# The last residual add moved from VectorE to adding DMAs, with an early store of the stream

### Which function is being tuned?

```python
def second_block(x, meta_tokens, ...):
    h = jnp.concatenate([meta, x], axis=1)
    mix = mixer(rms_norm(h, pre_mix_norm), w_in, ..., w_out)
    h = h + rms_norm(mix, post_mix_norm)
    ff = swiglu_2(rms_norm(h, pre_ffn_norm), w_gate, w_up, w_down)
    h = h + rms_norm(ff, post_ffn_norm)
    return h[:, N_META:, :]

def rms_norm(x, g):
    y = x * lax.rsqrt(jnp.mean(x * x, axis=-1, keepdims=True) + RMS_EPS)
    return y * g
```

### What was edited?

SyncE stores all of `h` into the output in one DMA of 2 MB in the middle of the second block's feed-forward; it waits until `h` has its last value before the final norm (`post_done` at 3 x `DT`). At the end VectorE only scales the tiles of `acc`, in place. GpSimd starts four DMAs of 512 KB, one after every second tile, that add `acc` to the output in memory. SyncE waits for these four, and no longer for a store. `post_done` is no longer counted up in the last norm.

```diff
@@ SyncE
         for u in range(ADDED[0] + 2, N_UNITS):
             load(u, u % 2, N_ADDED)
-        for n in range(4):
-            sync.wait_ge(post_done, 3 * DT + 2 * n + 2)
-            sync.dma_start(out.rearrange("p (a b) -> p a b", a=DT)[:, 2 * n:2 * n + 2, :],
-                           h[:, 2 * n:2 * n + 2, META:FULL]).then_inc(stored, 16)
-        sync.wait_ge(stored, 16 * 4)
+            if u == START["ffn_2"][0] + 12:
+                sync.wait_ge(post_done, 3 * DT)
+                sync.dma_start(out.rearrange("p (a b) -> p a b", a=DT), h[:, :, META:FULL]).then_inc(stored, 16)
+        sync.wait_ge(out_added, 16 * 4)
@@ GpSimd
+        pool.wait_ge(stored, 16)
+        for n in range(4):
+            pool.wait_ge(norm_scaled, scaled(7) + 2 * n + 2)
+            pool.dma_start(out.rearrange("p (a b) -> p a b", a=DT)[:, 2 * n:2 * n + 2, :],
+                           acc[:, 2 * n:2 * n + 2, :], accum_op=ALU.add).then_inc(out_added, 16)
@@ VectorE
         ffn("_2", 1)
-        norm_add(7, 3, "post_ffn2")
+        dve.wait_ge(std_ready, 2 * 7 + 2)
+        for k in range(DT):
+            stt(acc[:, k, :], acc[:, k, :], g_col("post_ffn2", k), std[:, 0:SEQ], ALU.mult, ALU.mult)\
+                .then_inc(norm_scaled, 1)
```

More of the change, by code:

```diff
@@ L310, in build @@
     stored = sem("stored")
+    out_added = sem("out_added")
     sq_done = sem("sq_done")
```

### What does the profiler show before the change?

One profiled execution on the slowest core, in us unless ns is written; L12 is line 12 of the kernel. 1 busy time (PEld: TensorE's weight loads), 2 busy tenths in 40 slices (PEclk: granted clock), 3 DMA queues, 4 the chain that ended last, 5 costly groups with the idle time before them and its releaser, 6 DMA issues.

```text
span 1897.9 us, 24462 instructions
## 1 busy us (share of the span) xinstructions
PE 1847.1 (97%) x9796; PEld 1581.4 (83%) x9796; DVE 1115.2 (59%) x1423; ACT 730.8 (39%) x868; POOL 32.6 (2%) x32
## 2 busy tenths in 40 slices
PE   9999999999999999999999999999999899999996
PEld 8898988789898888988788888887997688888885
DVE  6567566653636547356565554547688665454546
ACT  5676666433322333233432222224445642222222
POOL 2000000010000000000000000000000000000000
PEclk9999999999999999999999999999999899999998
DMA  5021111132122221112513222222467212222221
GB/s 180 24 70 64 44 45 45 45 122 85 61 89 77 88 99 66 67 67 79 191 45 111 88 100 99 88 95 82 112 178 190 99 45 93 106 88 91 108 89 45
DMA packets 24769, 168.96 MB, mean 89 GB/s; under 512 B 2688, under 2 KB 2944, under 8 KB 5248
## 3 DMA queue, kind: packets, MB, share of 16 engines
q1 hardware_dynamic: 23120, 156.51, 23.2%
q0 software_dynamic: 1584, 11.54, 3.0%
HBM read 154.40 MB, written 2.10 MB: 82 GB/s over the span
## 4 chain that ended last, share of the span: by engine, by line
PE 88%; DVE 5%; ACT 3%; issue 2%; DMA 1%; SPq 0%; DVEq 0%; ACTq 0%; POOL 0%; POOLq 0%
PE psum L531 27%; PE psum L533 27%; PE psum L532 27%; ACT w_hi L968 1%; PE psum L640 1%; PE psum L691 1%; PE psum L611 1%; PE psum L686 1%; DMA w_raw<-in_units 1%; DVE normed L1429 1%; DVE h L1456 1%; DVE w_lo L1423 1%; PE psum L593 0%; DVE normed L1473 0%; DVE acc L1596 0%
## 5 line engine op out<-in xcount | busy, mean ns | idle before, releaser
L531 PE MATMUL psum<-X_hi,w_hi 128*128 128x512 f32 (+1 forms) x1632 | 587.5, 360 | 2.7 <-DVE w_lo L1423 1.9
L532 PE MATMUL psum<-X_lo,w_hi 128*128 128x512 f32 (+1 forms) x1632 | 581.4, 356 | 0.0
L533 PE MATMUL psum<-X_hi,w_lo 128*128 128x512 f32 (+1 forms) x1632 | 581.3, 356 | 0.0
L968 ACT ACTIVATE w_hi<-w_raw 128x2048 fp32r<-128x2048 f32 x134 | 255.8, 1909 | 370.6 <-PE psum L533 363.5
L1423 DVE TENSOR_TENSOR w_lo<-w_raw,w_hi 128x2048 fp32r<-128x2048 f32 x123 | 281.6, 2290 | 135.2 <-ACT w_hi L968 135.2
L531 PEld LDWEIGHTS psum<-X_hi,w_hi 128*128 128x128 f32 x1632 | 306.6, 188 | 51.0 <-issue 4.2
L532 PEld LDWEIGHTS psum<-X_lo,w_hi 128*128 128x128 f32 x1632 | 307.0, 188 | 46.0 <-issue 2.4
L533 PEld LDWEIGHTS psum<-X_hi,w_lo 128*128 128x128 f32 x1632 | 306.6, 188 | 44.0
L1596 DVE TENSOR_TENSOR acc<-acc,psum 128x512 f32<-128x512 f32 x216 | 141.6, 683 | 58.9 <-PE psum L533 58.4
L533 PE MATMUL psum<-M_hi,w_lo 128*128 128x512 f32 x352 | 136.9, 389 | 0.0
L531 PE MATMUL psum<-M_hi,w_hi 128*128 128x512 f32 x352 | 136.9, 389 | 0.0
(11 more groups left out here) (288 smaller groups left out, 2631.0 us busy)
## 6 DMA issues: line engine op xcount, KB each, us to landing
w_raw<-in_units SPq DMA_DIRECT2D x140, 1024.0 KB, 4.8
w_lo<-w_raw POOLq DMA_DIRECT2D x11, 1024.0 KB, 6.9
h<-in_xfm SPq DMA_DIRECT2D x4, 528.0 KB, 6.5
h<-in_xfm SPq DMA_DIRECT2D x1, 2112.0 KB, 7.4
decay<-in_dec SPq DMA_DIRECT2D x4, 512.0 KB, 4.2
out<-h SPq DMA_DIRECT2D x4, 512.0 KB, 2.8
rot<-in_consts SPq DMA_DIRECT2D x1, 528.0 KB, 12.4
acc<-in_consts SPq DMA_DIRECT2D x1, 448.0 KB, 10.4
```

Of the source, the lines that this page charges most:

```text
L531: nc.tensor.matmul(dst, w2[0], x2[0], start=first, stop=False, skip_group_check=True)
L532: nc.tensor.matmul(dst, w2[0], x2[1], start=False, stop=False, skip_group_check=True)
L533: m = nc.tensor.matmul(dst, w2[1], x2[0], start=False, stop=last, skip_group_check=True)
L968: return nc.scalar.activation(out_, in_, f, **kw)
```

### How fast was the old version?

| what | value |
|---|---|
| time, median of 3 (range) | 1902.4 us (1900.66 to 1902.73) |
| profiled execution: its time, its span | 1899.65 us, 1897.9 us |
| PE busy | 1847.1 us, 97% of the span |
| DVE busy | 1115.2 us, 59% |
| ACT busy | 730.8 us, 39% |
| mean granted TensorE clock | 0.991 of full speed |

### What was predicted before the run?

The adding DMAs were taken to become the bound: 1887.0 + 10.3 = 1897.3 used up VectorE's gain (about 0), and 1.5 us more for the output in memory led to 1904.0 us, between 1900.0 and 1914.0.

### Did it help?

New time over old: 1.0016, so close to no change.

| | before | after |
|---|---|---|
| median of 18 runs (range) | 1902.37 us (1899.9 to 1902.86) | 1905.45 us (1902.82 to 1906.49) |
| profiled execution: its time, its span | 1899.65 us, 1897.9 us | 1906.24 us, 1904.5 us |
| first scale of the last norm to the end of the span | 14.4 us | 17.0 us |

The change makes the kernel slower by about 3 us: the ratio of after to before is 1.0016, with a 95% interval of 1.001 to 1.0023.

A forecast was written before the change was run, and what follows sets the result against it.

The forecast's parts named there:

- its sum: At the program's end: first packets at 1887.0 plus 10.3 us of adding gives 1897.3, against 1897.5 before; gain about 0.
- VectorE's chain: In the last norm: without the eight adds, scales take about 8 x 0.69 us; otherwise unbound, the end comes 4 us earlier.
- The price of adding: In the final DMAs: 4.9 us per MB, read from eleven earlier adding DMAs, so 10.3 us for 2.1 MB.
- the target in memory: In the final DMAs: output in memory must be read and written, unlike adds into SBUF; estimated 1.5 us more.
- The start: At the tail's beginning: first adding DMA issued near 1885.0, its packets moving 2 us later, at 1887.0.
- The early store: In the feed-forward: 2.1 MB cost some 6 us of DMA time beside weight loads, expected to be hidden.
- The strongest way to the other side: At the end: adding into memory runs as quickly as plain stores, the end follows VectorE, 1889.1 + 4.4, giving 1898.4 us.

### Why was the prediction right, and where its sum was short?

**The main cause.** The kernel became about 3 us slower because the DMA engines need 11.9 us to add 2.10 MB into memory, and the eight VectorE adds that this replaced had taken only 5.8 us of the chain. The run that shows it changed nothing but the adding: with the same four DMAs from GpSimd storing instead of adding, the tail (the time from the first scale of the last norm to the end of the span) fell from 17.0 to 10.2 us, and the kernel took 1897.9 us, 4.0 us less than the kernel before beside it (ratio 0.9977). So the shorter VectorE chain does bring 4 us; the adding takes some 7 us, and 3 us is what is left. In the traces the tail before was 11.2 us of VectorE, 2.8 us for the last store and 0.4 us to the end, 14.4 in all; after, it is 3.4 us to the first packets, 12.4 us of packets and 1.2 us to the end, 17.0 in all.

**The forecast** was 1904.0 us between 1900.0 and 1914.0, with "the same" as likeliest (0.52) and "slower" next (0.40). Measured: 1905.45 us, 0.16% slower, with an interval that is all above no change. The direction of the central value (slower by 1.6 us) and the mechanism were right; the size was about half of the 3.1 us measured.

**VectorE's chain gets shorter, but the end does not follow it.** This was the centre of the argument. Eight scales were put at 8 x 0.69 us = 5.5 us and took 5.39 us, so VectorE was through 5.8 us sooner. The 0.69 us is the length of an add, though, and a scale's own is 0.74; that the eight still fit in 5.39 us, 0.67 each, is because their records overlap when they follow one another (eight of 0.74 us would be 5.9 us), which the prediction did not reckon with. The DMA engines, idle 62% of the tail before, had packets to move in 12.4 us of the 17.0 after, and the four DMAs landed 5.4 us after issue for the first and 10.4 us for the last.

**The price of adding was read from another place of the same kernel.** Eleven adding DMAs into SBUF in the earlier part had occupied the DMA engines for 4.9 us for each MB, so 10.3 us were expected for 2.1 MB. With the four DMAs of the end adding into an SBUF tile instead of the output, they took 10.7 us of the engines, and into memory 11.9 us. The price carried over although the eleven move rows of 8 KB (128x2048 in float32) and the four of the end rows of 4 KB. The prediction put 1.5 us on top for the target in memory, an estimate that no row supports. Against the target in SBUF, memory took 1.2 us more of the engines, stretched the packets by 2.1 us (12.4 against 10.3) and made the tail 2.1 us longer (17.01 against 14.95). The reason it gave, that memory has to be read as well as written, is not shown: the page counts 154.40 MB read from memory in both kernels, and only the written bytes grow, from 2.10 to 4.19 MB. That the adding is the dearer part by far, and the target the cheaper one, was right. The Trainium skill, in "Collectives: The Full Stack", section "The bandwidth ceiling: the fold count and why AG ≠ RS ≠ AR", states of reduce-scatter that it is slower than all-gather not because the add in the DMA engines costs cycles, but because the add needs two source reads, and that this halves the rate. This case agrees in size: adding took 10.7 us of the engines into SBUF and 11.9 us into memory, against 5.2 us for the same packets stored into memory, factors of 2.1 and 2.3. That the second read is what costs here is not shown by any run.

**The start came out right by two errors that cancel.** First packets were expected 3.5 us after the first scale; they came at 3.4 us. But the first DMA was expected to be issued 1.5 us after the first scale and to move packets 2.0 us later; it was issued at 2.0 us and its packets moved 1.4 us later.

**What the sum had too small is the target in memory and the end.** It let packets run from 3.5 us after the first scale for 10.3 + 1.5 = 11.8 us, to 15.3 us, and compared this with the landing of the last store before, at 14.0 us. That is 1.3 us more, which the forecast has as 1.6. Measured, the packets ran for 12.4 us and ended at 15.8; the last DMA landed at 16.1, 0.3 us after its last packet, which the sum left out; and from that landing to the end of the span it took 0.9 us, where the kernel before needs 0.4. The packets (0.5 us in all, with the start 0.1 sooner), the landing (0.3) and the end (0.5) are the 1.3 us between the sum and the 2.6 us by which the tail grew. The longer end does not come from adding: it is 0.9 us too where the same four DMAs store, or add half the bytes, or add into SBUF, and 0.4 us in the two kernels in which SyncE issues the last stores. What in the way through GpSimd makes it was not tried. The remaining half microsecond to the 3.1 us of the medians is within what the runs scatter by: the interval of the ratio, 1.001 to 1.0023, is 1.9 to 4.4 us.

**The early store is hidden, as expected.** Added alone to the kernel before, it gave 1902.1 us against 1901.9 (ratio 1.0002, interval 0.9993 to 1.0011). ScalarE waits 7.7 us for TensorE before the next weight unit, with the store as without. In the changed kernel the time from the last ScalarE pass before the store to the first scale is 244.17 us, the same as in the kernel before.

**The strongest way to the other side** was that adding runs as fast as storing: 1898.4 us. With plain stores the kernel took 1897.9 us, so the number was close; it is only that adding does not run so fast. Its 4.4 us from the last scale to the last landing stand on no row, and 3.9 us were measured (the last issue at 5.7 us after the first scale and 3.6 us to its landing, against 5.4 us of scales).

### What carries over to other kernels?

Before an add is moved from a compute engine into a DMA at the end of a kernel, compare the engine's whole chain there with its last store (11.2 us of scales and adds and 2.8 us here) with the time in which the DMA engines can add the same bytes, its start and landing included (3.4 + 12.4 + 0.3 us for 2.1 MB into memory; storing those bytes occupies them for only 5.2 to 5.5 us). Here the second was the longer and set the end. Landing times that nearly double from the first DMA of a series to the last (5.4 to 10.4 us here), together with DMA engines that are never idle, say that the queue, and no longer the engine that feeds it, is the bound. Where VectorE was the bound, with plain stores, they grew only from 2.9 to 3.6 us.

### What did the runs show of the hardware that was not expected?

Halving the bytes of the adding DMAs at the same number of packets (576, rows of 2 KB instead of 4 KB) took the DMA engines' time only from 11.9 to 7.3 us, from 5.7 to 6.9 us for each MB: short rows added into memory are dear. Into SBUF, 8 KB rows took 4.9 us for each MB and 4 KB rows 5.1 us; 2 KB rows were not tried there. The stores show no such step: rows of 2 KB, in the kernel before, took 5.5 us for 2.10 MB, and rows of 4 KB, stored through GpSimd, 5.2 us, though these two also differ in the engine and queue that start them. GpSimd's own issue also depends on the adding: 0.87 us for a DMA that adds, 0.53 to 0.56 us for the same DMA that stores. What within a packet makes this part of an add was not tried.
